# Three gate/up pairs of a macaron decoder layer put into Strassen's form

**Profiler page.** The page is one execution under the profiler, slowest core; times in us unless marked ns, Lnnn a source line. Parts: engine busy times, 40 slices in busy tenths (PEclk is TensorE's granted clock), DMA queues, the critical chain, the costliest instruction groups (busy, mean ns, idle before and its releaser), DMA issues.

```text
span 1175.6 us, 24182 instructions; the slowest of 8 cores (1164.5 to 1175.6 us)
## 1 busy us (share of the span) xinstructions
PE 1114.5 (95%) x6350; PEld 583.8 (50%) x6350; DVE 812.2 (69%) x1380; ACT 308.3 (26%) x679; POOL 357.5 (30%) x462
## 2 busy tenths in 40 slices
PE   6899999999999999988999887999999999999996
PEld 5544444444544444565777643444444454444453
DVE  3788777677676675546888757876766777766647
ACT  3323131203231211145454422121211122212113
POOL 3235262303342641001111103352523034326302
PEclk7999999999999999999999999999999999999999
DMA  8898687857393646761312367672727264628224
GB/s 204 125 156 126 110 123 143 106 86 101 49 123 46 100 63 92 116 110 27 47 37 46 83 100 115 102 108 37 127 37 126 37 110 72 126 55 143 56 37 161
DMA packets 91770, 110.72 MB, mean 94 GB/s; under 512 B 49216, under 2 KB 49344, under 8 KB 91648
## 3 DMA queue, kind: packets, MB, share of 16 engines
q0 software_dynamic: 39232, 75.77, 42.9%
q1 hardware_dynamic: 52272, 33.21, 12.6%
q10 hardware_dynamic: 144, 0.20, 0.0%
HBM read 163.36 MB, written 10.03 MB: 147 GB/s over the span
## 4 chain that ended last, share of the span: by engine, by line
PE 79%; DVE 9%; issue 7%; DMA 4%; ACT 1%; DVEq 1%; POOL 0%; POOLq 0%; ACTq 0%
PE ps L1503 37%; PE ps L1564 27%; PE ps L1460 6%; PE ps L1538 3%; PE ps L1587 3%; PE ps L1628 2%; DVE scr L1334 2%; DMA wts<-ffn_up 1%; DVE scr L1363 1%; DMA wts<-w_in 1%; PE ps L1605 1%; DVE xres L1386 1%; DVE wts L1244 1%; DMA at<-pool_w 1%; DVE hp L1197 1%
## 5 line engine op out<-in xcount | busy, mean ns | idle before, releaser
L1564 PE MATMUL ps<-wts,at 128*128 128x512 bf16 x1408 | 332.3, 379 | 1.0 <-DVE xres L1303 1.0
L1503 PE MATMUL ps<-hT,wts 128*128 128x512 bf16 x1248 | 297.6, 380 | 8.5 <-DVE scr L1257 2.5
L1303 DVE SCALAR_TENSOR_TENSOR xres<-ps,xres 128x512 f32<-128x512 f32 x270 | 184.4, 689 | 121.6 <-PE ps L1564 120.5
L1503 PE MATMUL ps<-tx,wts 128*128 128x512 bf16 x936 | 222.3, 380 | 0.7 <-DVE wts L1244 0.6
L1564 PEld LDWEIGHTS ps<-wts,at 128*128 128x128 bf16 x1408 | 137.2, 98 | 165.6 <-issue 3.1
L1503 PEld LDWEIGHTS ps<-hT,wts 128*128 128x128 bf16 x1248 | 119.9, 98 | 159.8 <-issue 22.5
L1014 POOL TENSOR_TENSOR wts<-wts 128x512 bf16<-128x512 bf16 x172 | 192.7, 1156 | 0.9 <-DMA wts<-ffn_up 0.2
L924 POOL DMA_DIRECT2D wts<-ffn_up x45 | 31.9, 709 | 396.8 <-PE ps L1538 196.8
L1503 PEld LDWEIGHTS ps<-tx,wts 128*128 128x128 bf16 x936 | 91.5, 98 | 112.2 <-issue 4.4
L1077 ACT ACTIVATE scr<-ps 128x512 f32<-128x512 f32 x78 | 46.6, 598 | 221.4 <-PE ps L1503 221.4
L1084 ACT ACTIVATE scr<-scr 128x512 f32<-128x512 f32 x78 | 49.3, 632 | 205.7 <-DVE scr L1274 205.7
(11 more groups left out here) (88 smaller groups left out, 950.7 us busy)
## 6 DMA issues: line engine op xcount, KB each, us to landing
wts<-ffn_down POOLq DMA_DIRECT2D x44, 512.0 KB, 9.7
wts<-ffn_gate POOLq DMA_DIRECT2D x43, 512.0 KB, 7.4
wts<-ffn_up POOLq DMA_DIRECT2D x43, 512.0 KB, 7.6
xres<-xp SPq DMA_DIRECT2D x16, 512.0 KB, 10.5
yp<-xres SPq DMA_DIRECT2D x16, 512.0 KB, 2.7
wts<-w_in POOLq DMA_DIRECT2D x3, 768.0 KB, 15.2
gbc<-norm_ffn SPq DMA_DIRECT2D x2, 512.0 KB, 13.9
wts<-w_out POOLq DMA_DIRECT2D x2, 512.0 KB, 16.1
```

The lines of the kernel that those rows point to most:

```text
L1303: e.scalar_tensor_tensor(out=xs_, in0=ps[bank_of[u]][:, 0:512], scalar=0.5, in1=xs_, op0=ALU.mult, op1=ALU.add).then_inc(v_res, 1)
L1503: ins = e.matmul(ps[bank][:, :], lhsT=blkw(u.P, u.mat, W_OF[u.m])[:, 128 * k:128 * (k + 1)], rhs=rhs_of(h, u.m)[:, k, :], start=(u.m in (3 ...
L1564: ins = e.matmul(ps[bank_of[u]][:, 0:n], lhsT=a, rhs=wd(P)[:, j, c0:c0 + n], start=(k == 0), stop=(k == len(mm) - 1))
```

**Starting point.**

| what | value |
|---|---|
| median time | 1175.34 us |
| profiled execution | 1177.16 us, span of its slowest core 1175.6 us |
| TensorE matmul busy | 1114.5 us (95%) |
| VectorE busy | 812.2 us (69%) |
| ScalarE, GpSimd busy | 308.3 us (26%), 357.5 us (30%) |
| standard products of 512 columns (L1460) | 256, with 5.3 us of idle TensorE before them |
| Strassen products (L1503) | 2184 in two groups, idle 8.5 and 0.7 us before them |

**Task.**

```python
def swiglu(h, w_gate, w_up, w_down):
    return (jax.nn.silu(h @ w_gate) * (h @ w_up)) @ w_down

x = x + 0.5 * swiglu(rmsnorm(x, norm_ffn1), ffn1_gate, ffn1_up, ffn1_down)
x = x + mixer(rmsnorm(x, norm_mix))
x = x + 0.5 * swiglu(rmsnorm(x, norm_ffn2), ffn2_gate, ffn2_up, ffn2_down)
y = rmsnorm(x, norm_final)
```

**Patch.** Pairs 11, 33 and 43 are taken out of the standard set. For pairs 11 and 33, products 3 and 4 need two differences of token blocks, which the rest of the pass makes in place in `hT`. These two (`TC` 7 and 6) are now written into free buffers, one slot of the down weights and one of the activations `at`, during pairs 10 and 32, and so is one token sum (`TC` 0). The other token sums and the in-place differences are made within the first pair. The first pair takes all sixteen down projections of the block before it, and its own down weights are loaded after its product 3. The weight sums of pairs 11, 33 and 43 are made in pairs 10, 32 and 42. Pairs 12 and 34 now have only the gate sums on VectorE. The last pair is followed by all sixteen down projections of prompt tiles 8 to 15.

```diff
-STANDARD = frozenset((0, 11, 22, 33, 43))
+STANDARD = frozenset((0, 22))
-ALL_DVE = (1, 2, 12, 23, 34)
+ALL_DVE = (1, 2, 23)
...
         put((PR, P, 0, 1), (VW, P, 0))
+        first = h % 2 and P % NPAIR == 0
...
         put(*self.tail)
+        if first:
+            put((TC, h, 1), (TC, h, 2))
...
-        if h % 2 and P % NPAIR == 1:
+        if first:
             put((TC, h, 5))
         dn()
         put((PR, P, 1, 4), (PR, P, 1, 3))
         dn()
         put((PR, P, 1, 1), (VW, P, 1))
+        if P in (10, 32):
+            put((TC, h + 1, 7), (TC, h + 1, 6))
         dn()
         put((PR, P, 0, 6), (PR, P, 0, 7), (VC, P, 0, 22), (VC, P, 0, 11))
         put(*self.load(P + 2, "u"))
+        if first:
+            put((LW, P, "d"), (TC, h, 3), (TC, h, 4))
         sum_of(1, 5, 2, 1, 7, 6)
         dn()
         put((PR, P, 1, 5), (VV, P, 1))
+        if P in (10, 32):
+            put((TC, h + 1, 0))
...
-            if p == 0:
+            if P in STANDARD:
                 downs = self.first_pair(h, downs)
+            elif p == 0:
+                self.strassen(P, downs, (0, 0, 0, 1, 2, 2, 2, 2, 3, 2, 2), [], (5, 2, 1, 7, 6))
+                downs = []
...
+    def finish_strassen(self):
+        self.strassen(43, [], (), [], ())
+        blk = tuple(33 + p for p in BLOCKS[-1])
+        self.add(*self.tail, (SG, 43))
+        last = None
+        for tt in (12, 13, 14, 15, 8, 9, 10, 11):
+            self.add((DN, blk, tt, 0))
+            if last is not None:
+                self.add((FS, last))
+            self.add((DN, blk, tt, 1))
+            if last is not None:
+                self.add((FN, last))
+            last = tt
+        self.add((FS, last))
+        for i, (c0, n) in enumerate(((0, 512), (512, 256), (768, 256))):
+            self.add((DL, blk, i, c0, n))
+        self.add((FN, last))
...
+    def first_diff(P, m):
+        t = (W[:, 18432 + 2048 * (P % 4):18432 + 2048 * (P % 4 + 1)] if m == 3 else
+             AT[:, 1024 * (P % 4):1024 * (P % 4 + 1)].bitcast(BF16))
+        return t.rearrange("p (c t) -> p c t", c=4)
...
                     if u.k < 3 and (11 * u.h - 1, 1, 7) in products:
-                        e.wait_ge(s_prod, products[11 * u.h - 1, 1, 7])
+                        e.wait_ge(s_prod, products[11 * u.h - 1, 1, (1, 6, 7)[u.k]])
+                    if u.k in (6, 7):
+                        e.wait_ge(s_down, plan.down_of[11 * u.h - 4])
```

More of the change, by code:

```diff
@@ L197, in dn @@
         def dn():
-            for _ in range(at.pop(0)):
+            for _ in range(at.pop(0) if at else 0):
                 if downs:
@@ L239, in strassen @@
         dn()
-        if h % 2:
+        if h % 2 and P != 43:
             put((SG, P))
@@ L266, in first_pair @@
             self.add((TC, h, 3), (TC, h, 0), *w[2], *w[3], *w[4])
-        elif P:
-            self.add(gu[0], *tail, gu[1], (TC, h, 0), *d[0], (TC, h, 2), *w[0], (TC, h, 4))
-            self.add(gu[2], *w[1], *d[1], (TC, h, 1), *w[2], gu[3], (TC, h, 3), *w[3], *w[4])
         self.add(*d[2])
-        if h % 2:
-            self.add((SG, P))
         self.add(*d[3])
@@ L275, in first_pair @@
             self.add((LW, 2, "u"), (LW, 0, "d"), (LW, 1, "d"), (LD, 8))
-        elif h != 2:
-            self.add(*self.load(P + 2, "g"), *self.load(P + 2, "u"))
         return downs[12:]
@@ L322, in downs @@
         return [(DN, blk, tt, dh) for tt in tiles for dh in range(2)] + [
-            (LW, P + 4, "d") for P in blk if P + 4 <= 43 and P + 4 not in (22, 23, 24, 25)]
+            (LW, P + 4, "d") for P in blk if P + 4 <= 43 and P + 4 not in (11, 22, 23, 24, 25, 33)]
     def steps(self, h, p):
@@ L348, in finish @@
     def finish(self):
+        if 43 not in STANDARD:
+            self.finish_strassen()
+            return
         gu = [(GU, 43, jj, 1024 + 512 * k, 512, k * (1 - jj)) for k in range(2) for jj in range(2)]
@@ L662, in tok_blk, with rhs_of @@
         return hT[:, 4 * k:4 * k + 4, t0:t0 + 512]
-    def rhs_of(h, m):
+    def first_diff(P, m):
+        t = (W[:, 18432 + 2048 * (P % 4):18432 + 2048 * (P % 4 + 1)] if m == 3 else
+             AT[:, 1024 * (P % 4):1024 * (P % 4 + 1)].bitcast(BF16))
+        return t.rearrange("p (c t) -> p c t", c=4)
+    def rhs_of(P, m):
+        h = P // NPAIR
+        if P in (11, 33) and m in (3, 4):
+            return first_diff(P, m)
         if m in (1, 6, 7):
@@ L977, in _ @@
                         wait_used(e, *before_in[u.P, mat])
+                    if mat == 2 and u.P in (11, 33):
+                        e.wait_ge(s_prod, products[u.P, 1, 3])
                     pair_load(u.P, mat)
@@ L1221, in _ @@
                         e.wait_ge(q_st[2], 16)
-                    if u.k in (3, 4):
+                    if u.k in (3, 4) and 11 * u.h not in STANDARD:
+                        e.wait_ge(v_tc, TC_NO[u.h, 1 if u.k == 3 else 2])
+                    elif u.k in (3, 4):
                         read = plan.mul_of[11 * u.h] - (0 if u.k == 3 else 4 if u.h == 0 else 2)
@@ L1236, in _ @@
                                              (tx[:, 2, :, :], b21, b22, ALU.add), (b12, b12, b22, ALU.subtract),
-                                             (b21, b21, b11, ALU.subtract))[u.k]
+                                             (b21, b21, b11, ALU.subtract), None,
+                                             (first_diff(11 * u.h, 3), b12, b22, ALU.subtract),
+                                             (first_diff(11 * u.h, 4), b21, b11, ALU.subtract))[u.k]
                         e.tensor_tensor(out=out, in0=in0, in1=in1, op=op).then_inc(v_tc, 1)
@@ L1475, in _ @@
                     if u.m in (1, 6, 7, 3, 4):
-                        e.wait_ge(v_tc, TC_NO[h, {1: 0, 6: 1, 7: 2, 3: 3, 4: 4}[u.m]])
+                        e.wait_ge(v_tc, TC_NO[h, {1: 0, 6: 1, 7: 2, 3: 6 if u.P in (11, 33) else 3,
+                                                   4: 7 if u.P in (11, 33) else 4}[u.m]])
                     if u.m in (3, 4):
@@ L1504, in _ @@
                                        lhsT=blkw(u.P, u.mat, W_OF[u.m])[:, 128 * k:128 * (k + 1)],
-                                       rhs=rhs_of(h, u.m)[:, k, :], start=(u.m in (3, 4, 1) and k == 0),
+                                       rhs=rhs_of(u.P, u.m)[:, k, :], start=(u.m in (3, 4, 1) and k == 0),
                                        stop=(k == 3), skip_group_check=True)
@@ L1551, in _ @@
                             else:
-                                e.wait_ge(v_mc, plan.seq_of[P, 1] + 1)
+                                e.wait_ge(v_mc, plan.seq_of[P, 1] + (tt % 8 < 4))
                     wait_down_weights(u.blk)
```

**After the run.** The kernel now needs 0.98% more time.

The changed kernel takes 1186.35 us (median of 4 runs, 1185.97 to 1187.77) against 1175.37 us before: slower by 11.0 us, ratio 1.0098 with a 95% interval of 1.0084 to 1.0111. The profiled execution took 1186.42 us; its slowest core spans 1184.8 us.

A forecast was written before the change was run, and what follows sets the result against it. The prediction took TensorE to bound the kernel where the change acts. From 1175.3 us it took 5.2 us of saved products and added 3.5 us of TensorE waits, giving 1173.6 us, between 1170.4 and 1176.6.

The forecast's parts named there:

- the sum of TensorE's waits in the first pairs: At pairs 11 and 33, TensorE stands still about 2.2 us and 1.3 us, entered together as 3.5 us added.
- VectorE's queue at the start of the first pair: Added VectorE operations in pair 10 make VC some 3 us later, near 226.3 to 226.9 against 225.50 when TensorE wants pair 11.
- The gain: Three pairs in Strassen's form save 24 products of 0.216 us, 5.2 us of TensorE time, all on the path.
- the whole 1.7 us: In the last pair nothing else is on VectorE beside the products, so its full 1.7 us saving stays.
- The way to slower that was named: Sixteen evictions in each first pair outrun VectorE, losing some 4 us each, about 1178 us; slower by over 0.2%: chance 0.14.

**Why the prediction was wrong.**

The forecast was 1173.6 us, 1.7 less than before; the kernel took 1186.35 us, 11.0 more.

**The main cause: one token sum on VectorE was held up by GpSimd's weight sums, and TensorE's clock fell behind it.** Product 1 of pair 33 needs a sum of two token blocks (`TC` 0), which the change has VectorE make in pair 32. It took 4.88 us there, where the same operation takes 1.22 alone. It had begun while GpSimd was at five weight sums that the change had put there, and it ended 1.09 us after the last of them. TensorE stood still 4.61 us for it and then, on the slowest core, ran twelve matmuls in 4.99 us instead of 2.59 at a granted clock of 0.51. When GpSimd's sums were made to wait for that one operation, it took 1.22 us, the twelve matmuls took 2.60, and the stretch that holds pair 33 (from one VectorE operation of pair 31 to the same one of pair 35) fell from 87.76 us to 82.25 on two cores, and to 82.45 to 82.90 on three of four cores of another chip: about 5 of the 7.7 us lost there, and nearly half of the whole loss. By the slowest of four cores the kernel was then 7.4 us slower than before on one chip and 6.2 on another, instead of 11.0 (by the slowest of eight).

The Trainium skill's page "SBUF — State Buffer", section "Who interferes with whom", says that a VectorE instruction with two inputs in SBUF contends with a GpSimd instruction that reads SBUF, and that the order of issue decides which of them blocks. On the contention the traces agree: 4.88 us beside the sums, 1.22 without them. On the order they agree only in part: the token sum began during the second weight sum, and the three that came after still went first. The prediction added up VectorE's queue alone and never asked what the change puts on GpSimd beside it.

**The step that failed is the sum of TensorE's waits in the first pairs, 2.2 us in pair 11 and 1.3 in pair 33.** On the slowest core they were 5.1 and 9.3 us, slow matmuls included. Three terms were missing.

- The token sum beside GpSimd's weight sums: 3.7 us more than its 1.22, in pair 32 only.
- The lower clock after a wait: 2.4 us in pair 33 on the slowest core. In pair 11 it took 1.6 us on two cores of eight.
- The first down projections. They were put right behind product 5 of the first pair, and they need the activation of the pair in front, which is finished only after that pair's last products and two steps of VectorE on each of them. TensorE waited 2.27 us for it in pair 11 and 1.70 in pair 33. With the down projections put behind three more products, the stretch of pair 33 became another 1.8 us shorter, 80.43 against 82.25. In the old order sixteen standard matmuls (3.45 us) stood between the last products of the pair in front and the first down projection, where the changed kernel has four (0.86 us).

**What the prediction did count, VectorE's queue at the start of the first pair, was about the right size.** The forecast was that the step of VectorE that frees TensorE's bank (`VC`) and the token operations come late. With the weight sums out of the way, pair 33 waited 0.56 us for `VC` and 0.91 us for the token sum: 1.5 against the 1.3 forecast. In pair 11 all waits ahead of the down projections came to 2.8 against 2.2, 2.15 of them for `VC` and the token sum. With the two token differences that the change added to VectorE's queue cut from 2048 to 128 elements the waits for `VC` and the token sum vanished in both pairs, which was worth 1.4 us in pair 33 and 2.0 in pair 11.

**The gain was counted rightly, 24 matmuls of 0.216 us or 5.2 us, but not all of it was on the path.** For the last pair the forecast took the whole 1.7 us as gained because nothing else was on VectorE. Made alone, that pair did give back 1.5 us between pair 42 and the end, on four cores. That the number fits is luck: TensorE began its last matmul only 0.1 to 0.2 us sooner (45.61 to 45.66 us from the mark in pair 42, against 45.77), for one thing because it waited 1.1 us ahead of the pair's last products for VectorE's multiplications (`MU`). The other 1.4 us lie behind the last matmul. About 1.1 of it is the last stores, from whose start to the end it was 4.2 to 4.5 us before and 3.1 to 3.3 after. Why they ended sooner was not tried.

**The way to slower that was named, sixteen evictions for which VectorE doesn't catch up, did not happen.** At the start of the two first pairs none of TensorE's waits is for an eviction; they are for the token sums, for `VC` and for the activation. The time of 1178 us lay on the right side, for another reason.

So the first pairs could not win as they were built. Each has 1.7 us to give, and even with the weight sums behind and the down projections later the stretch of pair 33 stood at 80.43 us, against 80.02 in the standard form, and the one from pair 9 to pair 13 at 81.56 or more, against 79.91.

**What to carry to other kernels.**

When work is moved onto VectorE, list what GpSimd does at that moment as well as VectorE's own queue: here a token sum and weight sums, all of them with two inputs in SBUF, could not be added up side by side. The one that TensorE waits for should be let through first, by a wait on the other engine. Before counting saved matmuls, follow for each operation that is moved ahead which product it needs; a down projection that was hidden behind sixteen standard matmuls showed its chain as soon as they were gone. Look where a gain arises as well as how large it is: the last pair's lay almost all behind the last matmul. And don't price a wait of TensorE at its own length alone: on the slowest core 4.61 us of waiting cost 7.0, since the matmuls behind it ran at the lower clock.

**What the runs showed of the hardware that was not expected.**

- A blocked VectorE operation can lose its turn more than once. In pair 32 the token sum began during GpSimd's second weight sum, and the third, fourth and fifth (1.14 us each) still went first. In pair 10 the same operation waited for the rest of one sum and then ran, and GpSimd's third sum took 2.13 us instead of 1.15. What decides this was not found; it was the same on all eight cores.
- The lower clock does not follow the length of a single wait. In pair 11 all cores waited 2.2 to 2.3 us before the first down projection, and on two of the eight the next eight matmuls took about twice as long. Busy time and granted clock of the changed kernel behind that wait, first on such a core, then on another (columns as above):

```profile
235.40:239.50 4.10, 4.10 (x12) 1.51 (x13) 4.10 (x8) 0.04 (x1) 0.00 (x0) 0.58 0.76 194
```

```profile
231.50:235.50 4.00, 4.00 (x19) 1.84 (x20) 4.00 (x8) 0.60 (x1) 0.00 (x0) 1.00 0.71 117
```

The first core ran 12 matmuls in 4.1 us at a granted clock of 0.58, the second 19 in 4.0 us at 1.00.
